# x held back behind the first weights and stored block by block, the first weights fetched in halves, attention's weight requests reordered

## What was changed

- SyncE asks for x block 0 at once, for block 1 only when the first half of weight block 0 has landed, for block 2 when its second half has; the memory is asked for after weight block 1 has landed.
- GpSimd asks for weight block 0 at once, as two halves by columns, no longer behind a quarter of x. The weight columns of a SwiGLU input block are laid out gate, up, gate, up, so that the first half holds the first gate and the first up unit.
- The steps of a SwiGLU input are single units. In the first weight block the sum and norm of the next token block stand behind the first gate unit alone, except in token block 0, where they stay behind the first up unit.
- x is stored in SBUF token block by token block, as it lies in HBM; each request of x, and each write of the result, is one contiguous piece per partition.
- In the attention the second SwiGLU's first two weight blocks are asked for in sample step 13, no longer right after the last query unit (`("xq", 4, 7)`).

```diff
-                    yield ("in", ti, bi, s, 0)
-                    if i < 4:
+                for u in range(4):
+                    yield ("in", ti, bi, s, u)
+                    if f == 1 and (ti, bi) == (0, 0) and i < 4 and u == (0 if i else 1):
                         yield ("sq", "f1", i + 1)
                         yield ("nrm", "f1", i + 1)
-                    yield ("in", ti, bi, s, 1)
-                    continue
-                yield ("in", ti, bi, s, 0)
-                yield ("in", ti, bi, s, 1)
...
-    xT = sb("xT", [128, 8, NT], F32)
+    xT = sb("xT", [128, 8 * NT], F32)
...
+    xs = [xT[:, 8 * c0:8 * (c0 + n)].rearrange("p (k t) -> p k t", k=8) for c0, n in zip(C0, NS)]
...
-            pe.wait_ge(w_in[blk % 4], blk)
+            if blk == 0 and col < 256:
+                pe.wait_ge(w0_in, "half")
+            else:
+                pe.wait_ge(w_in[blk % 4], blk)
...
-                    _, ti, bi, s, jj = step
-                    jl = bi * 2 + jj
-                    unit(("g", f, ti, jl, s), act_out, B_IN[f, ti, bi], jj * 128, hT, s, (f"f{f}", s))
-                    unit(("u", f, ti, jl, s), dve_out, B_IN[f, ti, bi], 256 + jj * 128, hT, s)
+                    _, ti, bi, s, u = step
+                    unit(("gu"[u % 2], f, ti, bi * 2 + u // 2, s), dve_out if u % 2 else act_out, B_IN[f, ti, bi], u * 128, hT, s,
+                         (f"f{f}", s))
...
-                    if f == 1 and (ti, bi, jj) == (0, 0, 0):
+                    _, ti, bi, s, u = step
+                    first = f == 1 and (ti, bi) == (0, 0)
+                    if u % 2 or (first and u == 0):
                         continue
 
-                    for jl in ((0, 1) if f == 1 and (ti, bi) == (0, 0) else (bi * 2 + jj,)):
+                    for jl in ((0, 1) if first else (bi * 2 + u // 2,)):
...
-        for b, (i, q) in ((0, (0, 1)), (1, (3, 1)), (2, (4, 3)), (3, (4, 3))):
-            pool.wait_ge(x_in[i, q], (i, q))
-            fetch(b)
+        half = [ap.rearrange("p (k c) -> p k c", k=8) for ap in (wsl[0][:, :], wts_d[0:128, :])]
+        g.dma_start(out=half[0][:, :, 0:256], in_=half[1][:, :, 0:256]).then_inc(*w0_in.mark("half"))
+        g.dma_start(out=half[0][:, :, 256:512], in_=half[1][:, :, 256:512]).then_inc(*w_in[0].mark(0))
+        sent[0] = 1
+        pool.wait_ge(x_in[3, 1], (3, 1))
+        fetch(1)
+        pool.wait_ge(x_in[4, 3], (4, 3))
+        fetch(3)
...
+                if n == 13:
+                    fetch(B_AT["xo"][1] + 2)
             elif step == ("xq", 4, 3):
                 fetch(B_AT["xo"][1])
-            elif step == ("xq", 4, 7):
-                fetch(B_AT["xo"][1] + 2)
...
-            return (xT[:, k0:k1, C0[i]:C0[i] + NS[i]],
-                    x_d[:, 8 * C0[i] + k0 * NS[i]:8 * C0[i] + k1 * NS[i]].rearrange("p (k t) -> p k t", k=k1 - k0))
+            cols = slice(8 * C0[i] + k0 * NS[i], 8 * C0[i] + k1 * NS[i])
+            return xT[:, cols], x_d[:, cols], y_d[:, cols]
 
         for i in range(5):
+
+            if i == 1:
+                sp.wait_ge(w0_in, "half")
+            elif i == 2:
+                sp.wait_ge(w_in[0], 0)
             for q in range(4):
-                o_, i_ = x_part(i, 2 * q, 2 * q + 2)
+                o_, i_, _ = x_part(i, 2 * q, 2 * q + 2)
                 s.dma_start(out=o_, in_=i_).then_inc(*x_in[i, q].mark((i, q)))
+        sp.wait_ge(w_in[1], 1)
...
-                o_, i_ = x_part(i, 4 * half, 4 * half + 4)
+                i_, _, o_ = x_part(i, 4 * half, 4 * half + 4)
                 sp.wait_ge(h_made, ("fin", i, 2 * half + 1))
-                s.dma_start(out=y_d[:, 8 * C0[i] + 4 * half * NS[i]:8 * C0[i] + 4 * (half + 1) * NS[i]].rearrange("p (k t) -> p k t", k=4),
-                            in_=o_).then_inc(*y_st.mark((i, half)))
+                s.dma_start(out=o_, in_=i_).then_inc(*y_st.mark((i, half)))
...
-                put(B_IN[n, ti, bi], np.concatenate([w_i[:, c:c + 256], w_i[:, DFF + c:DFF + c + 256]], axis=1))
+                put(B_IN[n, ti, bi], np.concatenate([w_i[:, a:a + 128] for a in (c, DFF + c, c + 128, DFF + c + 128)], axis=1))
```

More of the change, by code:

```diff
@@ L364, in build_program @@
     x_in = {(i, q): Tally(sem(f"dma_x{i}_{q}"), 16) for i in range(5) for q in range(4)}
+    w0_in = Tally(sem("dma_w0_half"), 16)
     mem_in = Tally(sem("dma_mem"), 16)
@@ L372, in build_program @@
     tallies = [group, act_out, dve_out, sq_made, act_ln, rstd_made, h_made, act_copy, dve_step, mixed, const_made, kv_made,
-               init_in, poolw_in, mem_in, st_in, kv_st, st_st, y_st] + w_in + list(x_in.values()) + k_in + v_in
+               init_in, poolw_in, w0_in, mem_in, st_in, kv_st, st_st, y_st] + w_in + list(x_in.values()) + k_in + v_in
     banks, rstds, sgs = Slots(), Slots(), Slots()
@@ L614, in square_sub @@
                 act.wait_ge(dve_out, ("cb", 4, 3))
-            squares((stage, s), xT[:, :, C0[s]:C0[s] + NS[s]], NS[s], lambda o: x_last(stage, s, o))
+            squares((stage, s), xs[s], NS[s], lambda o: x_last(stage, s, o))
         def root(key, n):
@@ L780, in norm_apply @@
             c0, n = C0[s], NS[s]
-            dst = xT if stage == "fin" else hT
+            dst = xs[s] if stage == "fin" else hT[:, :, c0:c0 + n]
             r = rstd_of(key + (3,))
@@ L792, in norm_apply @@
             for k in [2 * q + r for q in quarters for r in range(2)]:
-                ins = v.scalar_tensor_tensor(out=dst[:, k, c0:c0 + n], in0=xT[:, k, c0:c0 + n], scalar=gains[:, GAIN[stage], k:k + 1],
+                ins = v.scalar_tensor_tensor(out=dst[:, k, :], in0=xs[s][:, k, :], scalar=gains[:, GAIN[stage], k:k + 1],
                                              in1=r[:, 0:n], op0=ALU.mult, op1=ALU.mult)
@@ L813, in add_half @@
                 dve.wait_ge(h_made, (f"f{f}", s, 3))
-            v.scalar_tensor_tensor(out=xT[:, o, c0:c0 + n], in0=bank(key)[:, 0:n], scalar=0.5, in1=xT[:, o, c0:c0 + n],
+            v.scalar_tensor_tensor(out=xs[s][:, o, :], in0=bank(key)[:, 0:n], scalar=0.5, in1=xs[s][:, o, :],
                                    op0=ALU.mult, op1=ALU.add).then_inc(*dve_out.mark(key))
@@ L821, in add @@
             dve.wait_ge(h_made, (stage, s, 3))
-            v.tensor_tensor(out=xT[:, o, c0:c0 + n], in0=bank(key)[:, 0:n], in1=xT[:, o, c0:c0 + n],
+            v.tensor_tensor(out=xs[s][:, o, :], in0=bank(key)[:, 0:n], in1=xs[s][:, o, :],
                             op=ALU.add).then_inc(*dve_out.mark(key))
@@ L843, in ffn @@
                 elif step[0] == "in":
-                    _, ti, bi, s, jj = step
-                    if f == 1 and (ti, bi, jj) == (0, 0, 0):
+                    _, ti, bi, s, u = step
+                    first = f == 1 and (ti, bi) == (0, 0)
+                    if u % 2 == 0 or (first and u == 1):
                         continue
                     c0, n = C0[s], NS[s]
-                    for jl in ((0, 1) if f == 1 and (ti, bi) == (0, 0) else (bi * 2 + jj,)):
+                    for jl in ((0, 1) if first else (bi * 2 + u // 2,)):
                         key = ("u", f, ti, jl, s)
```

## What the kernel has to compute

```python
def _swiglu_half(x, g, w_in, w_out):
    h = _rms(x, g)
    gate, up = jnp.split(h @ w_in, 2, axis=-1)
    return x + 0.5 * ((jax.nn.silu(gate) * up) @ w_out)
...
def _cross_attn(x, g_xq, w_xq, w_xo, mem_k, mem_v):
    b, t, _ = x.shape
    q = (_rms(x, g_xq) @ w_xq).reshape(b, t, N_XHEADS, XHEAD_DIM)
    s = jnp.einsum('bthd,bmhd->bhtm', q.astype(jnp.float32), mem_k.astype(jnp.float32)) * (XHEAD_DIM ** -0.5)
    p = jax.nn.softmax(s, axis=-1).astype(x.dtype)
    o = jnp.einsum('bhtm,bmhd->bthd', p, mem_v).reshape(b, t, N_XHEADS * XHEAD_DIM)
    return x + o @ w_xo
```

## The kernel as it stood

| what | before |
|---|---|
| median of 3 runs | 1443.1 us |
| the profiled execution, its own time | 1441.14 us |
| its span on the slowest core (core 4) | 1439.6 us |
| spans of the eight cores | 1433.5 to 1439.6 us |
| PE busy | 1386.3 us (96%) |
| DVE busy / ACT busy | 567.2 us (39%) / 375.3 us (26%) |
| DMA, mean over the span | 62 GB/s |
| what DMA moved from 836 to 842 us | 168 GB/s, its engines busy throughout |
| PE waits, in total: for squares (ACT) / for hT (DVE) | 13.4 us / 10.2 us |
| PE waits for the first weights | 8.1 us, once |

### One profiled run, no edit

One profiled execution on the slowest core, in us unless ns is written; L12 is line 12 of the kernel. 1 busy time (PEld: TensorE's weight loads), 2 busy tenths in 40 slices (PEclk: granted clock), 3 DMA queues, 4 the chain that ended last, 5 costly groups with the idle time before them and its releaser, 6 DMA issues.

```text
span 1439.6 us, 21537 instructions; the slowest of 8 cores (1433.5 to 1439.6 us)
## 1 busy us (share of the span) xinstructions
PE 1386.3 (96%) x7947; PEld 738.2 (51%) x7948; DVE 567.2 (39%) x1021; ACT 375.3 (26%) x719; POOL 43.1 (3%) x85
## 2 busy tenths in 40 slices
PE   4799999999999999999999979999999999999996
PEld 1355555555555555555555545555555555555553
DVE  2423522224222257877552236732442224322265
ACT  4513021110111234444334534331001110011132
POOL 0000000000000000000001111000000000000000
PEclk9899999999999999999999999999999999999998
DMA  9711171310712203003614796221131120311024
GB/s 246 146 23 34 26 147 30 58 31 1 147 30 38 51 17 59 17 1 63 115 30 87 134 170 111 36 39 30 30 59 30 30 39 21 59 30 31 0 101 148
DMA packets 25892, 89.75 MB, mean 62 GB/s; under 512 B 3776, under 2 KB 15168, under 8 KB 19776
## 3 DMA queue, kind: packets, MB, share of 16 engines
q0 software_dynamic: 11664, 66.20, 26.3%
q1 hardware_dynamic: 13552, 22.12, 4.7%
q10 hardware_dynamic: 576, 0.07, 0.0%
HBM read 142.97 MB, written 11.60 MB: 107 GB/s over the span
## 4 chain that ended last, share of the span: by engine, by line
PE 89%; DMA 4%; DVE 3%; ACT 2%; issue 2%; DVEq 0%; ACTq 0%; POOL 0%; SPq 0%; POOLq 0%
PE ps L421 83%; PE ps L410 2%; DMA Z<-cv 2%; DMA wsl<-wts 2%; DVE hT L793 1%; PE ps L515 1%; PE ps L526 1%; DVE xT L793 1%; DMA xT<-x 1%; PE ps L450 0%; PE ps L507 0%; PE ps L557 0%; PE ps L539 0%; DVE xT L814 0%; ACT rstd L621 0%
## 5 line engine op out<-in xcount | busy, mean ns | idle before, releaser
L421 PE MATMUL ps<-hT,wsl 128*128 128x440 bf16 (+1 forms) x4800 | 905.1, 350 | 18.6 <-DVE hT L793 10.2
L421 PEld LDWEIGHTS ps<-hT,wsl 128*128 128x128 bf16 x4800 | 469.5, 98 | 439.9 <-issue 36.5
L421 PE MATMUL ps<-U,wsl 128*128 128x440 bf16 (+1 forms) x2080 | 385.6, 347 | 0.0
L858 DVE TENSOR_TENSOR U<-ps,sg 128x440 bf16<-128x440 f32 (+1 forms) x220 | 133.9, 611 | 482.4 <-PE ps L421 479.5
L421 PEld LDWEIGHTS ps<-U,wsl 128*128 128x128 bf16 x2080 | 203.3, 98 | 179.0
L652 ACT ACTIVATE sg<-ps 128x440 f32<-128x440 f32 (+1 forms) x220 | 116.7, 533 | 600.7 <-PE ps L421 593.9
L814 DVE SCALAR_TENSOR_TENSOR xT<-ps,xT 128x440 f32<-128x440 f32 (+1 forms) x240 | 143.6, 609 | 137.1 <-PE ps L421 136.4
L793 DVE SCALAR_TENSOR_TENSOR hT<-xT,gains_sb,rstd 128x440 bf16<-128x440 f32 (+1 forms) x160 | 95.2, 665 | 86.9 <-ACT rstd L623 86.9
L606 ACT ACTIVATE sq<-xT 128x880 bf16<-128x880 f32 (+1 forms) x100 | 89.3, 923 | 102.2 <-DVE xT L814 56.5
L1042 POOL DMA_DIRECT2D wsl<-wts x48 | 25.5, 531 | 1116.6 <-PE ps L421 1051.0
L410 PE MATMUL ps<-sq,ones 128*128 128x440 bf16 (+2 forms) x208 | 45.3, 356 | 13.8 <-ACT sq L606 13.4
(11 more groups left out here) (62 smaller groups left out, 315.4 us busy)
## 6 DMA issues: line engine op xcount, KB each, us to landing
wsl<-wts POOLq DMA_DIRECT2D x44, 1024.0 KB, 8.9
Z<-ck POOLq DMA_DIRECT2D x16, 512.0 KB, 6.2
Z<-cv POOLq DMA_DIRECT2D x16, 512.0 KB, 8.6
xT<-x SPq DMA_DIRECT2D x16, 440.0 KB, 16.9
y<-xT SPq DMA_DIRECT2D x8, 880.0 KB, 4.0
wsl<-wts POOLq DMA_DIRECT2D x4, 768.0 KB, 7.3
xT<-x SPq DMA_DIRECT2D x4, 416.0 KB, 7.6
y<-xT SPq DMA_DIRECT2D x2, 832.0 KB, 3.9
```

What stands on the lines that cost most here:

```text
L421: ins = t.matmul(b[:, 0:n], lhsT=wsl[blk % 4][:, k * 512 + col:k * 512 + col + 128], rhs=rhs[:, k, C0[s]:C0[s] + n], start=(k == 0), stop= ...
L858: v.tensor_tensor(out=U[:, jl, c0:c0 + n], in0=bank(key)[:, 0:n], in1=sg[sgs.index.get(key, 0)][:, 0:n], op=ALU.mult).then_inc(*dve_out.ma ...
```

## Forecast, written ahead of the run

TensorE is busy 96% of the span, so only time in which it waits can be won. Start 7 us (3 and 4) and attention 7 us sum to 14 us: 1429 us, range 1424 to 1435 us.

## On the chip

The edit saved 1.4% of the run time.

| | before | changed |
|---|---|---|
| median of 4 runs | 1443.78 us | 1423.55 us (1422.21 to 1423.78) |
| ratio of the changed to the kernel before | | 0.9861, 95% interval 0.9849 to 0.9873 |
| the profiled execution, its own time | 1441.14 us | 1423.46 us |
| its span on the slowest core | 1439.6 us (core 4) | 1421.9 us (core 6) |
| mean of the eight cores' spans | 1435.9 us | 1418.9 us |

The change is 20.2 us, or 1.4%, faster.

What follows compares the result with a forecast made beforehand.

Steps and rivals of the forecast that it cites:

- the early weights: Start: weights asked for at once, beside x block 0 only, finish the first units near 24 us, not 27.2 us: about 3 us.
- the order of the sums: Start: sums of blocks 2, 3 and 4 skip an up unit, up to 2.8 us each, limited by ScalarE's squares to 1.3: 4 us.
- The attention: 7 us.: Attention: moving two weight blocks removes 7.9 us of K and V waits and about 1 us of clock, less a 2 us remnant.
- The remnant of 2 us at the last V: Attention: the last V, behind the two moved weight blocks, lands just in time; 2 us counted as a remaining wait.
- The feared loss: Late halved weights hold x block 1 beyond 27 us and the last V stalls TensorE 10 us or more: about 1447 us; slower 0.02.
- The tenths at the end: End of the kernel: contiguous result writes may save some tenths of a us.

## Afterwards

### Why the prediction was right in its direction and too small

The time fell by 20.2 us, from 1443.78 to 1423.55 us; 14 us was forecast, to 1429 us, with 1424 us as the lower end. The measured time lies just below that. At the start two misses partly cancelled, which is luck: for the early weights 3 us were forecast and none came, for the order of the sums 4 us were forecast and about 10 us came.

**The main cause is two reorderings, about 10 us each.** In the attention two weight blocks no longer stand in the queue ahead of the sample caches: with this alone the kernel before takes 1432.5 us, 10 us less. In the first weight block the sum of squares of the next token block is issued behind one unit and not two: with this alone undone, the changed kernel takes 1432.3 us, and its ratio to the kernel before on the same chip is 0.9931 and not 0.9861. With these two alone the kernel before takes 1424.5 us, which is all but 1 us of the gain.

**"Early weights: about 3 us."** This step failed; it gave nothing that can be measured. With the start's requests as before and all else changed the kernel takes 1423.03 us, against 1423.55 us (ratios to the kernel before on the same chip 0.9866 and 0.9861, inside each other's intervals). The step assumed that the first two units set the second sum. They are done earlier, at 25.1 us and not at 27.2 us, but the sum then waits for the squares of token block 1, whose x was held until the weights had landed at 17 us and lands itself at 28.2 us. In the mean of the eight cores ScalarE's root, which follows the second sum, starts at 28.3 us, before at 28.7 us. Ahead of it x block 0 (1.7 MB), x block 1 (1.8 MB) and the first weights (1 MB as bf16) must all land, and the DMA engines are busy for 95% or more of 12 to 36 us on all eight cores, in the kernel before and in the changed one. Four orders of these requests ran, and each only changed what comes last. With the weights whole and early x block 0 came late (1426.07 us); with the halves early and x not held the second half of the weights landed at 37.7 us (1433.3 us and more).

**"The sums of three blocks: 1.3 us each, limited by the squares: 4 us."** The mechanism was right, the size was not: about 10 us. It is the larger of the two terms that put the time below the range. Two things were mis-sized. First, the squares did not bind: in a round from one sum to the next the last square ends at 46.50 us and the gate unit at 46.56 us, so a full up unit is saved, 1.5 us a round (9.70 us and not 11.2 us at the high clock) or 4.5 us in three, still close to the 4 us forecast. Second, and more, the clock. Before, TensorE was busy 8.9 of 12 us in this stretch (36 to 72 us) and granted 0.87 to 1.00 on seven cores; on the slowest its clock fell to 0.78, a mixture of its two levels 1.2 and 2.4 GHz, and there a round took 12.7 or 13.2 us. With the shorter round TensorE is busy 10.2 of 12 us, and 18 of 24 windows of 12 us on the eight cores have the full clock, where 4 of 24 had it before. The clock is not a detail of some cores, since the metric is the slowest of eight: with the sums put back, cores with a mean clock of 0.996 ended 5 us later than the changed kernel's mean and those at 0.988 and 0.989 10 us later. The prediction had seen the ten matmuls in 3.50 us at the low clock, up to 2.8 us for each round, and then dropped that figure for the squares' sake.

**"The attention: 7 us."** Right in mechanism, 9.9 us in size. The waits were 7.9 us as read. The 2.0 us that remain are put down to the low clock behind them (granted 0.83 from 840 to 860 us), where 1 us had been counted. The remnant of 2 us at the last V did not come: it was used without a wait on the slowest core, and the longest such wait on any core is 0.6 us.

**The profiled run of before was a lucky one.** Its time was 1441.14 us, while the timed ones took 1442.5 to 1444.7 us. One of its eight cores had a mean clock below 0.99, and it was the slowest, 1439.6 us. In seventeen further runs of that kernel, on two chips, two to five of the cores were at 0.985 to 0.988 and ended at 1438.7 to 1443.5 us. So what was read from its trace, 17.7 us in all between the two profiles, was 2.5 us too little for the median.

The feared loss, late halves and a stall at the last V, did not come, but the first part of that fear was near: without the hold the second half of the weights lands 19 us later on the same core (35.1 us after its request, not 16.0 us). The tenths at the end came: 0.4 us from the last scaling to the end of the span.

### What to carry to other kernels

Where a kernel starts with DMA engines that are full, as here, asking earlier for one input can only make another the last; add up what must land before the unit in question, and reorder only if something that isn't needed yet stands in front. That was so in the attention (two weight blocks about 100 us ahead of their use, in front of caches needed at once) and not at the start. And a round that is bound by latency can be worth shortening on the engine with the gated clock beyond the length of what is taken out (here 4.5 us of units were worth about 10 us): price the round at both clocks, and take the worse for a metric of the slowest core.

### What the runs showed that was not expected

Holding back one transfer and cutting another repair each other's damage: the halves with the hold 1423.55 us, the halves without it 1433.3 us and more, the whole block with the hold 1426.07 us, neither halves nor hold nor early request 1423.03 us. Requests of x that are not held move the landing of a weight half from 16 to 35 us after its request; the sizes of the packets (500 bytes against 3000) are the likely reason. The nearest test has the block whole, in 144 packets, beside the same unheld x: it landed 13.2 to 14.3 us after its request. But it was also asked for some 6 us later, so the packets alone are not isolated.

Per MB landed, the weights, which turn f32 into bf16 on the way, occupy the DMA engines longer than x. In the first 24 us of the kernel before x took 60.6% of 16 engines for 4.10 MB, 57 us of one engine per MB, and the weights 25.2% for 1.05 MB, 92 us per MB; cut into halves, 136 us per MB (49.6% of 16 engines in 18 us). Each MB of weights landed is 2 MB read, so per MB read these are 46 and 68 us, for the whole block less than for x. The prices hold for this mix only: in the 18 us beside the halves x itself took 66 us per MB (41.6% for 1.82 MB).
